# Three of the eight expert items of a mixture-of-experts stage on 64 token slots instead of 96, with the experts ranked by count on the chip

## The edit

Items 2, 6 and 7, and every further item, become narrow: 64 slots as two blocks of 32 tokens, each with the two column halves of a weight tile on column groups of their own. A narrow up projection is four matmuls of 256 columns for each of its eight row blocks, and a narrow down projection has four of 512 columns for each chunk of 128 hidden rows. Expert 0 stays item 0; the other seven are ranked by their token counts, the three with the least take the narrow places, and an expert with more tokens than its item's slots gets further narrow items. The ranking and the list of items are made by VectorE in steps 1 and 2 of item 0, and SyncE reads the expert of every item from that list. The loops over items of ScalarE, VectorE and GpSimd are unrolled up to item 6, a narrow result leaves PSUM by one instruction and is added as half rows, and the last item's part at the end is narrow too.

```diff
+NARROW = 64
 PIECE = 32
+SLOTS = (CAP, CAP, NARROW, CAP, CAP, CAP, NARROW, NARROW)
+N_NARROW = SLOTS.count(NARROW)
+STATIC = len(SLOTS) - 1
+BY_COUNT = [0] + [i for i in range(1, E) if SLOTS[i] == NARROW] + [i for i in range(1, E) if SLOTS[i] == CAP]
...
+        sums_half = sums.rearrange("r (h n) -> (r h) n", h=2)
+
+        def narrow(it):
+            return not isinstance(it, int) or it >= STATIC or SLOTS[it] == NARROW
+
+        def wide_before(it):
+            return sum(not narrow(i) for i in range(it))
...
-            with sp.Fori(1, E) as it:
-                load_item(it, it, it - 1)
             sp.wait_ge(items_ready, 1)
             n_items = sp.value_load(items_i[0:1, NCOL:NCOL + 1], min_val=E, max_val=2 * E)
-            with sp.If(n_items > E):
-                with sp.Fori(E, n_items) as it:
-                    e = sp.value_load(items_i[0:1, bass.ds(it, 1)], min_val=0, max_val=E - 1)
-                    eb = sp.value_load(items_i[0:1, bass.ds(it - 1, 1)], min_val=0, max_val=E - 1)
-                    load_item(it, e, eb)
+            with sp.Fori(1, n_items) as it:
+                e = sp.value_load(items_i[0:1, bass.ds(it, 1)], min_val=0, max_val=E - 1)
+                eb = sp.value_load(items_i[0:1, bass.ds(it - 1, 1)], min_val=0, max_val=E - 1)
+                load_item(it, e, eb)
...
+                if narrow(it - 1) if isinstance(it, int) else True:
+                    pool.indirect_dma_start(out=sums_half, out_offset=bass.IndirectOffsetOnAxis(ap=put_now[:], axis=0), in_=down_rows[:, 0, :], in_offset=None,
+                                            compute_op=ALU.add).then_inc(put_done, 16)
...
+            for it in range(1, STATIC):
+                put(it)
+                take(it + 1)
+            with pool.Fori(STATIC, n_items) as it:
...
+            def rows_narrow(it):
+                act.wait_ge(put_ready, it)
+                act.wait_ge(put_done, it * 16 + 16)
+                nc.scalar.activation(down_rows[:, 0, :], bank(2), ACT.Copy, scale=gate_slot).then_inc(md_hi, 2)
...
+            def down_narrow(s, start, stop):
+                w = down_ring[DOWN_SLOT[s]]
+                for cc in range(4):
+                    h, c = divmod(cc, 2)
+                    for hf in range(2):
+                        for t in range(2):
+                            col, g = c * P + h * NARROW + t * PIECE, 2 * hf + t
+                            ins = mm(bank(2)[g * PIECE:(g + 1) * PIECE, :], a_T[:, col:col + PIECE], w[:, cc, hf * 512:(hf + 1) * 512],
+                                     start=(start and cc == 0), stop=(stop and cc == 3), skip_group_check=True)
+                return ins
...
+                    down_narrow(s, s == 0, s == MOE_STEPS - 1).then_inc(w_used[2], 1)
+                else:
+                    down_half(s, 0, s == 0, s == MOE_STEPS - 1)
+                    down_half(s, 1, s == 0, s == MOE_STEPS - 1).then_inc(w_used[2], 1)
...
+                    if narrow(it):
+                        for h in range(2):
+                            for t in range(2):
+                                g = 2 * h + t
+                                ins = mm(bank(kind)[g * PIECE:(g + 1) * PIECE, 0:256], e_in[:, k, t * PIECE:(t + 1) * PIECE],
+                                         w[:, k, h * 256:(h + 1) * 256], start=(k == 0), stop=(k == KD - 1), skip_group_check=True)
+                        continue
...
+                    turn(n, 2 if narrow(it) else 3)
...
-                def last_down(hf):
-                    if hf == 0:
-                        pe.wait_ge(down_landed[DOWN_SLOT[6]], down_in(n_items - 1, 6))
-                        pe.wait_ge(ma_done, steps)
-                    down_half(6, hf, False, True).then_inc(w_used[0], 1)
-
                 def last_rows(hf):
                     pe.wait_ge(md_lo, hf + 1)
+                    rows = slice(hf * NARROW, (hf + 1) * NARROW)
                     for tt in range(NT):
                         out, toks = bank(4 + 2 * hf + tt), slice(tt * P, (tt + 1) * P)
-                        mm(out[:, 0:HALF], onehot_T[0:CAP, toks], down_hi[0:CAP, hf, :], start=True, stop=False, skip_group_check=True)
-                        mm(out[:, 0:HALF], onehot_T[0:CAP, toks], down_lo[0:CAP, hf, :], start=False, stop=True, skip_group_check=True)
-                        for t in range(3):
-                            mm(out[:, HALF:512], onehot_T3[:, t, toks], down_hi[:, hf, t * P:(t + 1) * P], start=False, stop=False, skip_group_check=True)
-                            ins = mm(out[:, HALF:512], onehot_T3[:, t, toks], down_lo[:, hf, t * P:(t + 1) * P], start=False, stop=(t == 2),
-                                     skip_group_check=True)
-                        ins.then_inc(sc_done, 1)
-
-                last_down(0)
-                last_down(1)
-                pe.wait_ge(ohT_ready, 2)
+                        mm(out, onehot_T[rows, toks], down_hi[rows], start=True, stop=False)
+                        mm(out, onehot_T[rows, toks], down_lo[rows], start=False, stop=True).then_inc(sc_done, 1)
+
+                pe.wait_ge(down_landed[DOWN_SLOT[6]], down_in(n_items - 1, 6))
+                pe.wait_ge(ma_done, steps)
+                down_narrow(6, False, True).then_inc(w_used[0], 1)
...
+            def order_of_experts():
+                V.tensor_copy(ke, keys[:, :, 0:E])
+                V.tensor_copy(ce, combs[:, :, 0:E])
...
+                V.memset(cnt[:, 0:1], -1.0)
+                for rank_, i in enumerate(BY_COUNT):
+                    ins = V.memset(place[:, i:i + 1], float(rank_))
+                step(ins)
+                step(V.tensor_tensor(sq, along(cnt), down_the(cnt), ALU.subtract))
+                step(V.scalar_tensor_tensor(out=sq2, in0=sq, scalar=0.0, in1=jlt, op0=ALU.is_equal, op1=ALU.mult))
+                step(V.scalar_tensor_tensor(out=sq, in0=sq, scalar=0.0, in1=sq2, op0=ALU.is_lt, op1=ALU.add))
+                step(V.tensor_reduce(rank, sq, AX, ALU.add))
+                step(V.tensor_tensor(take_of[:, 0:E, :], along(rank), down_the(place), ALU.is_equal))
+                step(V.tensor_scalar(base_, rank, float(N_NARROW) + 0.5, float(NARROW - CAP), ALU.is_lt, ALU.mult))
+                step(V.tensor_scalar(base_, base_, float(CAP), None, ALU.add))
+                step(V.memset(base_[:, 0:1], float(CAP)))
+                step(V.tensor_tensor(over, counts, base_, ALU.subtract))
+                for k in range(3):
+                    ins = V.tensor_scalar(ovs[k], over, float(k * NARROW), None, ALU.is_gt)
+                step(ins)
...
+            def items_and_slots():
+                for k in range(3):
+                    step(V.tensor_tensor(sq, jlt, along(ovs[k]), ALU.mult))
+                    step(V.tensor_reduce(oranks[k], sq, AX, ALU.add))
...
+                step(V.tensor_scalar(items_f[:, NCOL:NCOL + 1], part1[:, 0:1], float(E), None, ALU.add))
...
+                    if first and s == 1:
+                        order_of_experts()
...
+                        items_and_slots()
...
-                            dve.wait_ge(put_done, it * 16 + 32)
-                            V.tensor_copy(put_now[:], put_next[:])
-                            V.tensor_copy(gate_slot, info_next[:, 3:4]).then_inc(put_ready, 1)
...
+                    if s == 3 and not first:
+                        dve.wait_ge(put_done, it * 16 + 32)
+                        V.tensor_copy(put_now[:], put_next[:])
+                        V.tensor_copy(gate_slot, info_next[:, 3:4]).then_inc(put_ready, 1)
...
```

More of the change, by code:

```diff
@@ L156, in build @@
         pool_step = at("pool_step", 28 * K + 992, [1])
-        tok_id, spare, spare_neg = stat[:, 72:74], stat[:, 74:75], stat[:, 75:76]
+        tok_id, spare, spare_neg, spare_half = stat[:, 72:74], stat[:, 74:75], stat[:, 75:76], stat[:, 76:77]
         gate_slot = stat[:, 62:63]
@@ L439, in take @@
                 pool.wait_ge(take_ready, it)
-                if isinstance(it, int):
+                if isinstance(it, int) and it == 1:
                     pool.wait_ge(put_done, 32)
@@ L778, in _, with rows_wide @@
                 gather_hi(t)
-            def rows_of(it):
+            def rows_wide(it):
                 act.wait_ge(put_ready, it)
@@ L787, in rows_of, with rest_wide @@
                     act.dma_start(down_rows[t * PIECE:(t + 1) * PIECE, :, HALF:512], rows_raw[CAP:P, :, t * P:(t + 1) * P]).then_inc(md_moved, 16)
-            def rest_of(it):
-                act.wait_ge(md_moved, it * 48)
+            def rest_wide(it):
+                act.wait_ge(md_moved, wide_before(it) * 48)
                 nc.scalar.activation(down_rows[0:CAP, :, HALF:512], down_rows[0:CAP, :, HALF:512], ACT.Copy, scale=gate_slot[0:CAP, :]).then_inc(md_hi, 1)
+            def rows_narrow(it):
+                act.wait_ge(put_ready, it)
+                act.wait_ge(put_done, it * 16 + 16)
+                nc.scalar.activation(down_rows[:, 0, :], bank(2), ACT.Copy, scale=gate_slot).then_inc(md_hi, 2)
```

(146 more changed lines are left out.)

18 lines of the change are left out of this document (7 added, 11 removed).

## What the kernel has to compute

```python
def moe_swiglu(h, w_router, wg, wu, wd):          # h: 256 tokens x 1024
    logits = (h @ w_router).astype(jnp.float32)
    top_v, top_i = lax.top_k(logits, TOP_K)       # TOP_K = 2 of 8
    gate = jax.nn.softmax(top_v, axis=-1)
    comb = jnp.sum(jax.nn.one_hot(top_i, N_EXPERTS, dtype=jnp.float32) * gate[..., None], axis=-2)
    out = jnp.zeros_like(h)
    for e in range(N_EXPERTS):                    # wg, wu: 1024 x 3584, wd: 3584 x 1024
        out = out + comb[..., e:e + 1].astype(h.dtype) * swiglu(h, wg[e], wu[e], wd[e])
    return out
```

## Baseline

| | us |
|---|---|
| median of 3 runs | 1586.27 |
| lowest and highest | 1583.72, 1590.59 |
| span of the profiled execution | 1585.4 |
| TensorE matmul busy | 1565.7 (99%) |
| TensorE weight load busy | 1445.3 (91%) |
| VectorE, ScalarE busy | 463.4 (29%), 396.3 (25%) |

### One profiled run, no edit

How to read it: one execution, slowest core, us unless ns; L and a number is a source line. 1 busy time by engine, 2 the same in 40 slices (tenths; PEclk the granted TensorE clock), 3 DMA queues, 4 the chain that set the end, 5 groups by cost and what they waited for, 6 DMA issues and landing times.

```text
span 1585.4 us, 43463 instructions
## 1 busy us (share of the span) xinstructions
PE 1565.7 (99%) x20135; PEld 1445.3 (91%) x20135; DVE 463.4 (29%) x688; ACT 396.3 (25%) x669; POOL 41.2 (3%) x63
## 2 busy tenths in 40 slices
PE   8999999999999999999999999999999999999997
PEld 7878888888887888999999999999999999999997
DVE  5756556666676763300000000000000000000002
ACT  6644444443656443201101101101001101101101
POOL 1000000000000000000000000000000000000001
PEclk9999999999999999999999999999999999999999
DMA  8525325455543446999999999999998999999943
GB/s 337 211 75 193 133 98 209 182 185 178 222 160 139 181 160 242 376 427 424 422 415 405 393 420 381 370 424 359 396 419 352 400 401 375 404 393 373 405 174 109
DMA packets 41192, 472.44 MB, mean 298 GB/s; under 512 B 4816, under 2 KB 6432, under 8 KB 11456
## 3 DMA queue, kind: packets, MB, share of 16 engines
q1 hardware_dynamic: 35280, 454.33, 71.3%
q0 software_dynamic: 3632, 13.58, 2.7%
q10 hardware_dynamic: 2112, 1.88, 0.4%
HBM read 463.18 MB, written 5.90 MB: 296 GB/s over the span
## 4 chain that ended last, share of the span: by engine, by line
PE 96%; DVE 2%; DMA 1%; ACT 1%; issue 0%; POOL 0%; POOLq 0%; DVEq 0%; SPq 0%; ACTq 0%
PE PS L1432 23%; PE PS L1429 14%; PE PS L1403 12%; PE PS L1157 9%; PE PS L1399 7%; PE PS L868 6%; PE PS L870 5%; PE PS L869 5%; PE PS L1158 4%; PE PS L1391 2%; DMA w1v<-wl_dram 1%; PE PS L1219 1%; PE PS L1199 1%; PE PS L940 1%; DVE wlo L1515 1%; PE PS L913 1%
## 5 line engine op out<-in xcount | busy, mean ns | idle before, releaser
L1432 PE MATMUL PS<-ring,e_in 128*32 128x128 f32 x5376 | 597.4, 273 | 0.0
L1429 PE MATMUL PS<-ring,e_in 128*32 128x384 f32 x5376 | 589.2, 487 | 0.0
L1432 PEld LDWEIGHTS PS<-ring,e_in 128*32 128x32 f32 x5376 | 582.4, 110 | 0.0
L1403 PE MATMUL PS<-down,a_T 128*32 128x128 f32 x2688 | 302.8, 273 | 0.0
L1399 PE MATMUL PS<-down,a_T 128*32 128x384 f32 x2688 | 299.1, 486 | 0.0
L1403 PEld LDWEIGHTS PS<-down,a_T 128*32 128x32 f32 x2688 | 292.8, 110 | 0.0
L2078 DVE TENSOR_TENSOR hid_tok<-PS,hid_tok 128x384 f32<-128x384 f32 x56 | 31.2, 558 | 845.9 <-PE PS L1432 845.9
L1429 PEld LDWEIGHTS PS<-ring,e_in 128*32 128x32 f32 x5376 | 214.4, 109 | 8.0 <-issue 7.7
L1515 DVE TENSOR_TENSOR wlo<-stage,whi 128x2048 fp32r<-128x2048 f32 (+2 forms) x54 | 169.7, 3143 | 94.0 <-ACT whi L484 93.9
L1157 PE MATMUL PS<-pairB,whi 128*128 128x512 f32 x480 | 169.2, 397 | 1.7 <-DVE wlo L1515 1.2
L484 ACT ACTIVATE whi<-stage 128x2048 fp32r<-128x2048 f32 (+2 forms) x56 | 146.6, 2621 | 94.7 <-PE PS L870 52.4
(11 more groups left out here) (364 smaller groups left out, 1443.5 us busy)
## 6 DMA issues: line engine op xcount, KB each, us to landing
ring<-wm_dram SPq DMA_DIRECT2D x112, 2048.0 KB, 14.4
down<-wm_dram SPq DMA_DIRECT2D x56, 2048.0 KB, 14.6
stage<-wl_dram SPq DMA_DIRECT2D x20, 2048.0 KB, 8.1
stage<-wf_dram SPq DMA_DIRECT2D x33, 1024.0 KB, 4.8
stage<-wl_dram SPq DMA_DIRECT2D x4, 1816.0 KB, 8.3
w1k<-wl_dram SPq DMA_DIRECT2D x2, 2048.0 KB, 8.2
w1v<-wl_dram SPq DMA_DIRECT2D x2, 2048.0 KB, 8.3
third<-wl_dram SPq DMA_DIRECT2D x2, 1816.0 KB, 9.6
```

Source lines behind the costliest of these rows:

```text
L1403: ins = mm(bank(2 + hf)[CAP:P, t * P:(t + 1) * P], a, w[:, c, cols + HALF:cols + 512], start=(start and c == 0 and t == 0), stop=(stop and ...
L1429: mm(bank(kind)[rows, 0:3 * P], e_in[:, k, rows], w[:, k, 0:3 * P], start=(k == 0), stop=(k == KD - 1), skip_group_check=True)
L1432: ins = mm(bank(kind)[CAP:P, t * P:(t + 1) * P], e_in[:, k, t * PIECE:(t + 1) * PIECE], w[:, k, 3 * P:4 * P], start=(k == 0 and t == 0), s ...
```

## On the chip

Faster: a run takes 4.6% less time than it did.

| | before | after |
|---|---|---|
| median, us | 1587.88 (4 runs) | 1514.5 (4 runs) |
| lowest to highest, us | 1583.72 to 1590.59 | 1511.5 to 1515.95 |
| ratio, 95% interval | | 0.9536 (0.9519 to 0.9554) |
| span of the profiled execution, us | 1585.4 | 1509.7 |
| TensorE matmul busy | 1565.7 (99%) | 1454.0 (96%) |

The account below looks back on a forecast made before the run. The prediction took TensorE to pace the expert stage before, and DMA loads to limit narrow items. 1586 us, less 114 us of TensorE work, plus 27 us given back by DMA, made about 1499 us, range 1474 to 1535 us.

Parts of the forecast that it names:

- the other two terms: Whole kernel: the 1586 us start and the 114 us of TensorE work that three narrow items remove from the path.
- TensorE sets the pace before: Expert stage before: TensorE busy throughout mid-stage, DMA close behind at 390 GB/s and a share of 0.97; item about 115.4 us.
- A narrow step takes two thirds, 10.9 us, and the three items remove 114 us: Narrow items: step 10.9 us against 16.34, item about 77 us; three remove 3 x 38, about 114 us of TensorE.
- DMA gives 27 us back: Weight loads: TensorE waits about 20 us in items 6 and 7, a few more in item 2 and behind the last tile.
- the 14 MB: Weight rings: ten places, less about three in use or in flight, hold some 14 MB ahead, by estimate.
- Item 2 is just covered: Narrow item 2: lacks about 12 MB, which the some 14 MB held ahead just covers; three wide items then refill it.
- DMA reaches 426 GB/s, 104 us an item: Weight loads: 44 MB an item at 426 GB/s, the highest rate before the rings were full, 104 us against 77 of TensorE.
- A ninth item, 1603 us: Rival: a least loaded expert exceeds 64 tokens, a ninth item streams 44 MB, 104 us, ending about 1603; slower given 0.13.

## Review

### Why the prediction was right in direction and some 15 us too low

The main cause of the outcome is TensorE work on the path: with the loads halved, so that no tile is waited for, the kernel before takes 1588.0 us and the changed one 1471.5 us, 116.5 us less. The weight loads give 43.0 us of that back, and 1514.5 us remains. The prediction was 1586 - 114 + 27 = 1499 us; the give-back is 16 us larger than its 27, and the other two terms are off by 2 us each and cancel.

- *TensorE sets the pace before.* Right: halving the loads of the expert stage behind the first fill of the rings left the kernel before at 1588.03 us, ratio 1.0001 (0.9986 to 1.0015). A DMA share of 0.97 cost it nothing that could be measured.
- *A narrow step takes two thirds, 10.9 us, and the three items remove 114 us.* Right: the step is 10.84 us against 16.34, and the two kernels with half loads differ by 116.5 us.
- *DMA gives 27 us back.* This term was mis-sized: 43.0 us. Each of an item's seven steps loads two up tiles and one down tile of 2.1 MB, into seven and three ring places. The term was 20 us of waits in items 6 and 7 and a few us each in item 2 and behind the last tile, because 14 MB that the rings hold ahead were to cover just about the 12 MB that item 2 lacks. Against half loads, items 6 and 7 took 26.6 us longer and items 2 and 3 together 14.5 us. The step that failed is the 14 MB, counted from ten ring places less about three in use or under way; and in item 2, as the trace has it, the order of the loads, which the sum left out.
- *How much was ahead.* By the issue and landing times in the trace, five up tiles of item 6 had landed at 1302.49, when TensorE turns that item's rows: 10.5 MB. Two of the ten places still held the last two down tiles of item 5, two more loads were under way, and one place had just come free. SyncE's issues just before (start us, us, queue, line, count):

```profile
1291.56 0.85 SPq L347 DMA_DIRECT2D down<-wm_dram  x2
1297.41 19.53 SPq L352 DMA_DIRECT2D ring<-wm_dram  x4
```

  The two down tiles, the last of item 5 and the first of item 6, landed 9.6 and 14.0 us after their issue, and the first of the up tiles 13.5 us after its own. At the start of item 2, 862.95 us, again five up tiles had landed. Items 6 and 7 need 88 MB; less 10.5 MB, 77.5 MB at 426 GB/s take 182 us, 28 us more than the 154 us of TensorE that the prediction gave them, and 26.6 us was measured. So the bytes account for the time of these two items. The windows from there to the end of the loads agree (stretch, length, busy us of five engines, clock, DMA share, GB/s):

```profile
1302.00:1397.00 95.00, 93.72 (x1453) 53.23 (x1447) 5.10 (x18) 12.45 (x35) 2.87 (x4) 1.00 1.00 413
1397.00:1411.00 14.00, 0.42 (x4) 0.20 (x8) 0.00 (x0) 0.00 (x0) 0.00 (x0) 0.56 1.01 430
1411.00:1486.00 75.00, 68.77 (x948) 31.88 (x944) 3.27 (x14) 5.18 (x13) 2.98 (x4) 0.92 1.01 422
```

  95 us at 413 GB/s, 14 at 430 and 75 at 422 are 77 MB, and 11 us at 212 GB/s behind them 2 MB, the rows of the items among them. DMA's share is 1.00 or 1.01 in all three, though 0.93 at 373 GB/s for 12.6 us of the first, from 1309.4 us.
- *Item 2 is just covered.* It was not: items 2 and 3 took 14.5 us longer. Here the bytes do not explain it. From 862.95 us to 961.7, where the long wait begins, 20 tiles landed by the trace, and those that TensorE had to have by then, the tile of that wait included, are 19. TensorE stands 11.04 us, to 972.73, for the last down tile of item 2. SyncE issues four up tiles of item 3 ahead of it:

```profile
919.50 14.63 SPq L352 DMA_DIRECT2D ring<-wm_dram  x4
937.22 0.85 SPq L347 DMA_DIRECT2D down<-wm_dram  x2
```

  Three of the four are used only behind that down tile, and landing them takes 15 us at 426 GB/s, by estimate. With the down tile two up tiles earlier in the order of every item this wait was gone, but others grew (below), so no run shows what the order alone costs.
- *A cost that the prediction did not have.* TensorE's granted clock falls in a long wait and stays low for some us behind it. Down projections of the changed kernel (start us, us, engine, line; in brackets the wait ahead), and the windows behind the first of these waits, with the columns as above:

```profile
1410.58 6.16 PE L1440 MATMUL PS<-down,a_T 128*32 128x512 f32 x32 [14.57 <-DMA down<-wm_dram]
...
1441.23 6.19 PE L1440 MATMUL PS<-down,a_T 128*32 128x512 f32 x32 [6.23 <-DMA down<-wm_dram]
```

```profile
1410.50:1416.80 6.30, 6.22 (x33) 1.43 (x34) 0.00 (x0) 0.00 (x0) 0.00 (x0) 0.59 0.99 421
1416.80:1424.00 7.20, 7.20 (x134) 4.29 (x138) 0.00 (x0) 1.35 (x3) 1.79 (x2) 1.00 1.00 425
```

  The 32 matmuls of a down projection take 6.2 us behind these two waits and 4.93 us behind the wait of 11.04 us, against 3.4 to 3.6 us otherwise: 6 to 7 us in all. With the 33.7 us of waits that is some 40 us, and the profiled executions with full and with half loads are 40.6 us apart. How much the slower matmuls add to the time by themselves is not shown: where the bytes set the time, a quicker projection only waits longer for the next tile. The clock is 0.56 in the window from 1397 to 1411, nearly all wait, and 0.59 in the projection behind it, so mostly the lower of its levels, 1.2 GHz; in the next window it is 1.00. The Trainium skill (TensorE: Matmul & The Clock Gate, Part 1: The HAM clock gate) says that the array's clock is gated by how busy it has lately been; the trace agrees, with that 0.56.
- *DMA reaches 426 GB/s, 104 us an item.* Right: 413 to 430 GB/s in the windows with narrow items, and 426 before the rings were full. The Trainium skill (DMA: Bandwidth & Descriptors, Where 436 GB/s comes from) names 425 GB/s, measured for 16 MB, which agrees. The same section says that about 358 GB/s, one core's half of what its stack of HBM gives two, binds from HBM to SBUF; by that a 44 MB item would take 123 us by estimate, longer than TensorE's 116 us, and the measured 426 GB/s decides against it here, where one core runs.
- *A ninth item, 1603 us.* It did not come: 56 products, eight items of seven steps.

So that the loads give the 43.0 us back is shown by the half loads. That it is their bytes in items 6 and 7, and in item 2 more their order on a busy queue, is read from the traces; three further kernels bear on it. With the narrow items moved to the end and nothing else changed the kernel took 1528.5 us, 14.0 us more, within the 10 to 25 us forecast from bandwidth: DMA moved only 390 to 395 GB/s in the wide items before them. With the last down tile of each item two up tiles earlier in the order it took 1530.2 us, and with it one up tile later 1528.5 us. Both leave a free ring place empty in the wide items while SyncE waits for another, and DMA fell there from 401 to 406 GB/s to 390 to 392. In the first TensorE's waits for weight tiles grew from 33.7 to 46.1 us, though the wait of 11.04 us was gone. Neither rise was forecast in full: the theory that bandwidth alone counts had no change for the earlier place and a gain for the later one, the theory of the order a gain for the earlier and a rise of 5 to 10 us for the later. The lower rate was read from the traces afterwards. An order that puts the down tile first behind narrow items alone, and leaves the wide ones as they are, was not tried, nor were more ring places. From 757 to 1429 us the changed kernel's DMA averaged 413.5 GB/s; at 426 throughout, the same bytes would take some 20 us less, by estimate, which bounds what more places could win there.

### What to carry to other kernels

Here a stage was 99% one engine, its loads ran at a share of 0.97, and a cut of that engine's work by a third made the cut parts load-bound. Price such parts by their bytes at the rate that the trace shows while the rings are still filling, and take from that only what has truly landed for them, read from issue and landing times and not counted from ring places: here 10.5 MB and not 14. Then ask which tile each wait ends on, and what stands ahead of it in the queue. Put the cheap items apart, with dear ones between them that let the loads catch up: together at the end they cost 14 us more here. A load moved ahead in an in-order queue holds back those behind it until its own place is free: moved so in every item, it cost 15.7 us, though the wait that it was to end did end.

### What the runs showed of the hardware that was not expected

A share of 0.97 of DMA's time cost TensorE nothing: half the bytes left the time at a ratio of 1.0001. The share says little about the room left: 0.97 went with 390 GB/s, and 1.01 with 426. And TensorE runs slower behind a long wait: behind waits of 14.57, 6.23 and 11.04 us the next down projection took 6.2, 6.2 and 4.9 us in place of 3.4 to 3.6 us.
